# Transpositions one by one between the long matmuls of the next step

**Trace summary.** How to read it: one execution, slowest core, us unless ns; L and a number is a source line. 1 busy time by engine, 2 the same in 40 slices (tenths; PEclk the granted TensorE clock), 3 DMA queues, 4 the chain that set the end, 5 groups by cost and what they waited for, 6 DMA issues and landing times.

```text
span 615.2 us, 8822 instructions
## 1 busy us (share of the span) xinstructions
PE 603.8 (98%) x3161; PEld 505.1 (82%) x3161; DVE 377.6 (61%) x572; ACT 316.2 (51%) x532; POOL 50.5 (8%) x46
## 2 busy tenths in 40 slices
PE   8899999999999999999999999999999999999995
PEld 7787787888888888888888788788888888888884
DVE  2864664487765565655388455747976565656634
ACT  4755566656453544535184545764763534535422
POOL 1420130010000000000114000400100000000001
PEclk9999999999999999999999999999999999999998
DMA  8953334327756647465256434322586557465201
GB/s 311 333 199 105 112 134 137 104 94 255 259 177 201 208 152 242 152 216 193 69 178 234 136 125 150 115 90 70 179 298 215 196 160 241 145 210 199 102 0 69
DMA packets 58650, 104.08 MB, mean 169 GB/s; under 512 B 1744, under 2 KB 34816, under 8 KB 58624
## 3 DMA queue, kind: packets, MB, share of 16 engines
q1 hardware_dynamic: 57712, 102.31, 49.4%
q10 hardware_dynamic: 912, 1.43, 0.6%
HBM read 102.69 MB, written 1.05 MB: 169 GB/s over the span
## 4 chain that ended last, share of the span: by engine, by line
PE 91%; ACT 2%; DMA 2%; issue 2%; POOL 2%; DVE 0%; SPq 0%; POOLq 0%; ACTq 0%; DVEq 0%
PE psum L879 19%; PE psum L753 18%; PE psum L755 17%; PE psum L754 17%; PE psum L882 10%; PE psum L823 2%; DMA raw<-in_w_in 2%; PE psum L760 1%; PE psum L814 1%; PE psum L839 1%; PE psum L840 1%; POOL roped L326 1%; PE psum L859 1%; PE psum L855 1%; PE psum L838 1%
## 5 line engine op out<-in xcount | busy, mean ns | idle before, releaser
L510 DVE TENSOR_TENSOR w_lo<-raw,w_hi 128x1024 fp32r<-128x1024 f32 (+1 forms) x192 | 232.5, 1246 | 53.5 <-ACT w_hi L375 53.5
L375 ACT CAST w_hi<-raw 128x1024 fp32r<-128x1024 f32 x192 | 190.5, 1047 | 8.3 <-DMA raw<-in_w_in 7.6
L879 PE MATMUL psum<-xt,w_hi 128*128 128x512 f32 x512 | 160.8, 395 | 0.0
L753 PE MATMUL psum<-w_hi,ot_hi 128*128 128x512 f32 x320 | 127.0, 397 | 0.0
L755 PE MATMUL psum<-w_hi,ot_lo 128*128 128x512 f32 x320 | 124.8, 390 | 0.0
L754 PE MATMUL psum<-w_lo,ot_hi 128*128 128x512 f32 x320 | 124.7, 390 | 0.0
L882 PEld LDWEIGHTS psum<-xt,w_lo 128*128 128x128 f32 x512 | 96.2, 188 | 22.4
L882 PE MATMUL psum<-xt,w_lo 128*128 128x256 f32 x512 | 100.6, 278 | 0.0
L879 PEld LDWEIGHTS psum<-xt,w_hi 128*128 128x128 f32 x512 | 80.2, 189 | 2.4
L753 PE MATMUL psum<-w_hi,xt 128*128 128x512 f32 x192 | 79.9, 416 | 0.5 <-DVE xt L516 0.3
L455 ACT COPY up_cross<-psum 128x512 f32<-128x512 f32 x32 | 18.8, 587 | 118.8 <-PE psum L882 118.8
(11 more groups left out here) (78 smaller groups left out, 482.0 us busy)
## 6 DMA issues: line engine op xcount, KB each, us to landing
raw<-in_w_up SPq DMA_DIRECT2D x32, 1024.0 KB, 5.6
raw<-in_w_down SPq DMA_DIRECT2D x32, 1024.0 KB, 6.9
raw<-in_w_in SPq DMA_DIRECT2D x22, 1024.0 KB, 5.5
raw<-in_w_out SPq DMA_DIRECT2D x8, 1024.0 KB, 4.8
raw<-in_w_in SPq DMA_DIRECT2D x4, 512.0 KB, 5.1
x<-in_x SPq DMA_DIRECT2D x1, 512.0 KB, 4.6
x<-in_x ACTq DMA_DIRECT2D x1, 512.0 KB, 8.4
final_gain<-in_final_norm SPq DMA_DIRECT2D x1, 512.0 KB, 6.0
```

Source lines behind the costliest of these rows:

```text
L375: act.copy(w_hi[:, slot, part], raw[:, slot, part]).then_inc(hi_done, 1)
L510: dve.tensor_tensor(w_lo[:, slot, part], raw[:, slot, part], w_hi[:, slot, part].bitcast(F32), ALU.subtract).then_inc(split_done, 1)
L753: pe.matmul(out, s_hi, m_hi, start=first, stop=False)
L879: pe.matmul(up_banks[b][:, f, :], w_hi[:, slot, cols[f]], xt[:, k, :, :].rearrange("p a b -> p (a b)"), start=k == 0, stop=False)
```

**Timings so far.**

| what | value |
|---|---|
| time, median of 3 | 617.68 us |
| time of the profiled execution | 616.95 us |
| its span | 615.2 us |
| TensorE busy | 603.8 us (98%) |
| VectorE busy | 377.6 us (61%) |
| ScalarE busy | 316.2 us (51%) |
| mean granted TensorE clock | 0.996 |
| TensorE's share of the chain that ended last | 91% |

**Computes.**

```python
def hybrid_layer(x, ...):
    h = rms_norm(x, attn_norm)
    proj = h @ w_in
    qa, ka, va, qd, kd, vd = jnp.split(proj, [...], axis=-1)
    qa = apply_rope(split_heads(qa, N_HEADS_MOBA), cos, sin)
    ...
    out_a = rms_norm(merge_heads(moba_attention(qa, ka, va)), moba_out_norm)
    out_d = rms_norm(merge_heads(dilated_attention(qd, kd, vd)), dil_out_norm)
    x = x + jnp.concatenate([out_a, out_d], axis=-1) @ w_out
    h = rms_norm(x, mlp_norm)
    x = x + jnp.square(jax.nn.relu(h @ w_up)) @ w_down
    return x
```

**Modification.** The transpositions that belonged behind step s are now issued in step s + 1, one in front of each of that step's first matmuls (four for q or k, three for probabilities). The products with v and the scores stay behind the step. The last head's three stay a group behind the last step. Two entries of the table for q and k move by one step.

```diff
-QKT_AT = {12: 0, 13: 1, 20: 2, 21: 3, 38: 4, 40: 5, 44: 6, 47: 7}
+QKT_AT = {12: 0, 14: 1, 20: 2, 22: 3, 38: 4, 40: 5, 44: 6, 47: 7}
...
-            def three(out, s_hi, s_lo, m_hi, m_lo, first, last):
+            def three(out, s_hi, s_lo, m_hi, m_lo, first, last, l=None, s=None, i=0):
+                if s is not None:
+                    between(l, s, i)
                 pe.matmul(out, s_hi, m_hi, start=first, stop=False)
+                if s is not None:
+                    between(l, s, i + 1)
                 pe.matmul(out, s_hi, m_lo, start=False, stop=False)
+                if s is not None:
+                    between(l, s, i + 2)
                 return pe.matmul(out, s_lo, m_hi, start=False, stop=last)
...
-                w_hi[:, c % RING, cols], w_lo[:, c % RING, cols], k == 0, k == KT - 1)
+                w_hi[:, c % RING, cols], w_lo[:, c % RING, cols], k == 0, k == KT - 1,
+                l, s, 3 * t)
...
-            def attention(l, s):
-                if s in QKT_AT:
...
+            def turn_qk(l, s, i):
+                n = QKT_AT[s]
+                j = n // 2
+                if i == 0:
                     pe.wait_ge(rope_done, l * 8 + 2 * j + 2)
                     pe.wait_ge(qk_copied, l * 8 + n + 1)
                     pe.wait_ge(p_copied, l * N_HEADS + sum(x_ < s for x_ in PT_AT) + 1)
+                k, t = divmod(i, TOK)
+                f = 2 * (n % 2) + k
+                turned_qk = pe.transpose(t_bank[:, i * P:(i + 1) * P], roped[:, j % 2, t, f * P:(f + 1) * P],
+                                         ident[:, :])
+                if i == 3:
+                    turned_qk.then_inc(qk_turned, 1)
+
+            def turn_p(l, s, i):
+                h = PT_AT[s]
+                if i == 0:
                     pe.wait_ge(exp_done, l * N_HEADS + h + 3)
                     pe.wait_ge(p_copied, l * N_HEADS + h + 1)
                     pe.wait_ge(qk_copied, l * 8 + sum(x_ <= s for x_ in QKT_AT) + 1)
+                turned_p = pe.transpose(t_bank[:, i * P:(i + 1) * P], probs[:, h % 2, i * P:(i + 1) * P],
+                                        ident[:, :])
+                if i == 2:
+                    turned_p.then_inc(p_turned, 1)
...
+            def between(l, s, i):
+                before = s - 1
+                if before in QKT_AT and i < 4:
+                    turn_qk(l, before, i)
+                if before in PT_AT and i < 3:
+                    turn_p(l, before, i)
+
+            def attention(l, s):
+                if s == TAIL - 1:
+                    for i in range(3):
+                        turn_p(l, s, i)
+                if s in PV_AT:
+                    for i in range(3):
+                        times_v(l, s, i)
```

More of the change, by code:

```diff
@@ L790, in project_in, with project_out @@
                     last = three(banks[2 * (g % 2) + t][:, :], xt[:, k, 0, tok], xt[:, k, 1, tok],
-                                 w_hi[:, c % RING, cols], w_lo[:, c % RING, cols], k == 0, k == KT - 1)
+                                 w_hi[:, c % RING, cols], w_lo[:, c % RING, cols], k == 0, k == KT - 1,
+                                 l, s, 3 * t)
                     if t == TOK - 1 and s % 2 == 1:
                         last.then_inc(weights_used, 1)
-            def project_out(l, acc, k, u, t, n, first, last):
+            def project_out(l, acc, k, u, t, n, first, last, s=None):
                 c = u // 2
@@ L800, in project_out @@
                 return three(acc[t][n][:, :], ot_hi[:, k, tok], ot_lo[:, k, tok],
-                             w_hi[:, c % RING, cols], w_lo[:, c % RING, cols], first, last)
-            def attention(l, s):
-                if s in QKT_AT:
-                    n = QKT_AT[s]
-                    j = n // 2
+                             w_hi[:, c % RING, cols], w_lo[:, c % RING, cols], first, last, l, s, 3 * n)
+            def turn_qk(l, s, i):
+                n = QKT_AT[s]
+                j = n // 2
+                if i == 0:
                     pe.wait_ge(rope_done, l * 8 + 2 * j + 2)
@@ L821, in attention, with times_v @@
                     pe.wait_ge(qk_copied, l * 8 + sum(x_ <= s for x_ in QKT_AT) + 1)
[L822 to L828, removed]
+                turned_p = pe.transpose(t_bank[:, i * P:(i + 1) * P], probs[:, h % 2, i * P:(i + 1) * P],
+                                        ident[:, :])
+                if i == 2:
+                    turned_p.then_inc(p_turned, 1)
+            def times_v(l, s, i):
+                h = PV_AT[s]
+                st, hh = h // SET_HEADS, h % SET_HEADS
+                if i == 0:
                     pe.wait_ge(p_copied, l * N_HEADS + h + 2)
@@ L833, in attention @@
                         pe.wait_ge(o_done, l * 4 + h // 4)
[L834 to L837, removed]
+                cols = slice(hh * HEAD_DIM, (hh + 1) * HEAD_DIM)
+                pt = probs_t[:, h % 2, :]
+                o0 = o_bank[:, h % 4 * HEAD_DIM:(h % 4 + 1) * HEAD_DIM]
+                o1 = o_bank[:, (4 + h % 4) * HEAD_DIM:(5 + h % 4) * HEAD_DIM]
+                if i == 0:
                     pe.matmul(o0, pt[:, 0:P], v[:, st, 0, cols], start=True, stop=True)
+                elif i == 1:
                     pe.matmul(o1, pt[:, P:2 * P], v[:, st, 0, cols], start=True, stop=False)
+                else:
                     pe.matmul(o1, pt[:, 2 * P:3 * P], v[:, st, 1, cols], start=False, stop=True)\
                         .then_inc(pv_done, 1)
+            def between(l, s, i):
[11 more added lines that the diff above has]
+                        times_v(l, s, i)
                 if s in QK_AT and QK_AT[s] % 2 == 0:
@@ L943, in _ @@
                             for n in range(2):
-                                mm = project_out(l, acc_d, k, u + k - k0, t, n, k == 0, k == 3)
+                                mm = project_out(l, acc_d, k, u + k - k0, t, n, k == 0, k == 3,
+                                                 2 * u + 2 * t + k - k0)
                             if t == TOK - 1:
```

**Predicted.** The prediction took the kernel to be bound by TensorE, busy for 603.8 of 615.2 us. It summed 617.7 + 6.5 (seams) - 1.5 (rope) - 0.5 (probabilities) + 1 (copy) to about 622 us, range 612 to 627.

**Outcome.** The kernel needs nearly the same time, 0.17% more.

The changed kernel takes 618.45 us (median of 19 runs, 617.45 to 619.55), the kernel before 617.57 us beside it (19 runs). The ratio is 1.0017, with a 95% interval of 1.001 to 1.0023: about 1 us slower, within 0.3%. The profiled execution has a span of 615.7 us.

The account below looks back on a forecast made before the run.

Parts of the forecast that it names:

- 108 new seams at 0.06 us, 6.5 us: TensorE, long matmuls behind short float32 work: 54 more seams a layer, 108 in two, cost 0.06 us each, 6.5 us.
- the 1.5 us of waiting for GpSimd's rope should go: TensorE's q and k transpositions come a step later, so their 1.5 us of waiting for GpSimd's rope goes.
- The term for waits for probabilities: Waits for probabilities: 0.5 us taken off the forecast time.
- The term of 1 us for products with v that wait for the copy: Products with v have only a step's last matmuls to wait out ScalarE's copy: perhaps 1 us more in waits.
- The strongest case on the other side: Long matmuls' loads hide under single transpositions, seams cost nothing, each transposition falls below 0.107 us: 612 us; chance of faster 0.32.

**Why the prediction was wrong.**

The time, 618.45 us, lies inside the forecast range of 612 to 627, but a slowdown of 4.3 us was forecast, and about 1 us was measured, within the 0.3% that had been given a chance of 0.13. (The terms of the sum as they stand give 623.2 us, not 622.) That the forecast had the right sign is largely luck: without the term that failed, the same sum gives 616.7 us, a gain of 1 us.

**The main cause of the measured 1 us is one head at the end of each layer's attention.** Head 14's three transpositions, spread over the first half of step 55, end later in relation to the work around them, and ScalarE's copy of them starts only at 116.26 us, directly in front of two activations that before had been waiting for TensorE. The activations, a weight cast and the last head's copy follow in ScalarE's order, and the last head's products with v stand still: the gap between the two heads' products is 1.02 us instead of 0.23, in both layers, 1.6 us in all. With only head 14's transpositions put back as a group behind step 54, the gap is 0.23 us and the ratio to the kernel before falls from 1.0017 (1.001 to 1.0023) to 0.9993 (0.9984 to 1.0002). Those 3 of a layer's 77 single transpositions are worth some 1.4 us in the traces of the two layers (0.68 and 0.71). Up to the last-but-one head the changed kernel is ahead of the kernel before, by 0.28 us in layer 0 and 0.35 in layer 1; then it loses 0.79 us in each.

**The step that failed: 108 new seams at 0.06 us, 6.5 us.** A seam is a place where a long matmul follows short float32 work. Behind a product with v, a long matmul takes 0.32 us to the next start instead of 0.23. From the longer mean record of all first matmuls of a product (416 ns against 390) the prediction concluded that it costs something of the kind behind a transposition too, 0.06 us of the 0.09 on top of the transposition's own 0.107. The long matmul does take 0.32 us to the next start there, but the transposition in front of it gives up as much: it takes 0.03 us instead of 0.107, and the two together take 0.34 us, what they took apart (0.107 + 0.23). With all transpositions in a group in front of the next step instead, 21 steps of a layer with 26 transpositions take only 0.06 to 0.09 us less, with 18 seams fewer. So a seam behind a single transposition costs at most 0.005 us, and 108 of them about 0.5 us and not 6.5. The trace before could have shown it: three transpositions in a group and the long matmul behind them took 0.56 us (51.26 to 51.82), against 0.55 for the four taken apart.

**A step that failed for another reason: the 1.5 us of waiting for GpSimd's rope should go.** It was argued that the transpositions of q and k come a step later. For the first of them this is no move at all: in front of the first matmul of step 13 is the same place in TensorE's order as behind the last matmul of step 12. The wait that counts, 1.3 us, stayed; 0.2 us went.

**The term for waits for probabilities, 0.5 us to be gained, had the right sign.** Behind step 35 TensorE had waited for ScalarE's exponentials; with scores of the next heads issued first, this wait is gone, and that stretch takes 0.22 us less in each layer. Another 0.37 us a layer, which the sum did not have, is gained from step 47 to the last-but-one head, where a transposition now stands between a head's products or scores and the next long matmul; that the filled seams are the reason is read from the timelines and not isolated by a run.

**The term of 1 us for products with v that wait for the copy was right in kind,** and of about the right size: 1.6 us. But it was put down to the steps in general. There the copy came in time; the wait appears only at the end of the layer's attention, where ScalarE has extra work in front of the last copy.

**The strongest case on the other side,** 612 us, had two parts. That the seams behind single transpositions cost next to nothing was right. That each transposition would then fall below its 0.107 us was not: 0.34 us for the pair leaves 0.11 for the transposition.

What stays open: between steps 37 and 42 the changed kernel takes about 0.2 us a layer more than the kernel before, and 0.30 us more than the kernel with all transpositions in a group in front of the next step. This was read from the traces as a wait on the one transposition bank and not isolated by a run of its own.

**What to carry to other kernels.**

Price a change in instruction order by the distance between starts in the timeline, not by the length of a record, and add up both sides of a seam: here the long matmul took 0.09 us more and the transposition in front of it 0.08 less. Look first for the seam that the change will make in the trace before; here it stood there 22 times. Then follow each moved instruction to the engine that consumes it, above all for the last item of a pipeline: a result that comes later on a full engine moves everything behind it in an in-order engine, however idle that one is on average (51% busy here). And "in front of the next step" is the same place as "behind this one" for the first instruction; only what is spread out moves.

**What was not expected of the hardware.**

A single transposition of 128x128 between long float32r matmuls took the same 0.11 us as one in a group (0.34 us for the pair; 0.107 in the group), although the weights of the long matmul behind it had to come in under it. The long matmul begins only 0.03 us after it and then takes 0.32 us to the next start. Behind the products with v the first long matmul took 0.32 us to the next start; where a transposition stands between, 0.35 us hold both the transposition and the matmul (101.11 to 101.46), so most of that seam's extra 0.09 us was filled.
